# One low half of a weight split moves from VectorE to GpSimd, in four pieces between the inverse roots

### What is the reference?

```python
def rms_norm(x, w):
    x32 = x.astype(F32)
    y = x32 * lax.rsqrt(jnp.mean(x32 * x32, axis=-1, keepdims=True) + EPS)
    return (y * w.astype(F32)).astype(x.dtype)

def dilated_attention_mixer(h, w_in, q_norm, k_norm, w_out):
    proj = h @ w_in
    ...

def reference(x, pool_norm, ..., att_norm, att_w_in, ...):
    h = rms_norm(x, pool_norm[0])
    x = x + pool_mixer(h, pool_w_in[0], pool_w_group[0], pool_scale[0], pool_w_out[0])
    h = rms_norm(x, att_norm[0])
    x = x + dilated_attention_mixer(h, att_w_in[0], att_q_norm[0], att_k_norm[0], att_w_out[0])
    return x
```

### What does the change do?

VectorE's `weight_low(0)` is taken out of `norm_x(1)`. GpSimd makes the same low half in four pieces of 128 x 512: two after the inverse root of tile 2, two after that of tile 3, and then goes on with the roots of tiles 4 to 7. The last piece raises `a_lo`; VectorE waits for it before its own `weight_low(1)`, so that the counts keep their order.

```diff
@@ -1128,6 +1128,16 @@
                 inverse_roots(layer, *range(TB))
+            def first_weight_low(parts):
+
+                pool.wait_ge(a_hi, 1)
+                for part in parts:
+                    i, at = part // 2, slice(512 * (part % 2), 512 * (part % 2) + 512)
+                    last = nc.gpsimd.tensor_tensor(weight(0, True)[:, i, at], weight_source(0)[:, i, at],
+                                                   weight(0, False)[:, i, at].bitcast(F32), ALU.subtract)
+                if 3 in parts:
+                    last.then_inc(a_lo, 1)
+
             def third_sum(g):
                 pool.wait_ge(z_ready, GB * g + 2)
@@ -1148,7 +1158,11 @@
                     third_sum(g)
                 for c in range(GB):
                     diff_low(g + 1, c)
-            norm_x(1)
+            inverse_roots(1, 0, 1, 2)
+            first_weight_low((0, 1))
+            inverse_roots(1, 3)
+            first_weight_low((2, 3))
+            inverse_roots(1, *range(4, TB))
             for z in range(16 * len(ROTATED)):
                 pool.wait_ge(a_sq, HALF * (z + 1))
                 nc.gpsimd.tensor_scalar(qvar[:, z % 4, :], qss[:, z % 4, :], 1.0 / HD, EPS, ALU.mult,
@@ -1818,7 +1832,6 @@
                 add(3)
                 scale(2)
                 lows(0)
-                weight_low(0)
                 add(4)
                 lows(1)
                 scale(3)
@@ -1832,6 +1845,7 @@
                 scale(6)
                 lows(4)
                 scale(7)
+                dve.wait_ge(a_lo, 1)
                 weight_low(1)
                 weight_sum(0, 1)
                 lows(5)
```

### What did one profiled run look like?

How to read it: one execution, slowest core, us unless ns; L and a number is a source line. 1 busy time by engine, 2 the same in 40 slices (tenths; PEclk the granted TensorE clock), 3 DMA queues, 4 the chain that set the end, 5 groups by cost and what they waited for, 6 DMA issues and landing times.

```text
span 1680.2 us, 23792 instructions
## 1 busy us (share of the span) xinstructions
PE 1656.5 (99%) x8294; PEld 1404.1 (84%) x8294; DVE 1148.6 (68%) x1962; ACT 837.6 (50%) x1948; POOL 269.6 (16%) x292
## 2 busy tenths in 40 slices
PE   8999999999999999999999999999999999999999
PEld 8888888778888878888888888888888889999877
DVE  5885677677985687586868356774468336666575
ACT  6453333432441463475655246573456268885453
POOL 2000000004312100141423013240023000004440
PEclk9999999999999999999999999999999999999999
DMA  6133333484411424332332414332334646767774
GB/s 191 51 125 127 123 102 101 151 321 155 175 49 52 143 103 145 106 120 83 125 117 84 155 61 155 107 114 88 125 112 140 230 165 220 251 212 228 256 264 156
DMA packets 146276, 243.12 MB, mean 145 GB/s; under 512 B 17264, under 2 KB 55152, under 8 KB 145136
## 3 DMA queue, kind: packets, MB, share of 16 engines
q1 hardware_dynamic: 141264, 224.31, 39.9%
q10 hardware_dynamic: 4896, 17.30, 2.8%
HBM read 161.75 MB, written 79.82 MB: 144 GB/s over the span
## 4 chain that ended last, share of the span: by engine, by line
PE 91%; DVE 4%; DMA 2%; issue 1%; ACT 1%; SPq 0%; ACTq 0%; POOL 0%; DVEq 0%
PE pair L1186 26%; PE pair L1188 26%; PE pair L1187 26%; PE pair L1509 4%; PE pair L1481 3%; PE pair L1439 3%; PE pair L1489 2%; DMA ubuf<-diff_spill 1%; DMA raw<-in_pool_w_out_dram 1%; PE pair L1207 1%; DMA xs<-in_x_dram 0%; DMA raw<-in_pool_w_in_dram 0%; DVE w L1586 0%; DVE w L1669 0%; DVE hTl L1757 0%
## 5 line engine op out<-in xcount | busy, mean ns | idle before, releaser
L1186 PE MATMUL pair<-w,turnh 128*128 128x512 f32 x640 | 249.0, 389 | 0.0
L1187 PE MATMUL pair<-w,turnh 128*128 128x512 f32 x640 | 249.0, 389 | 0.0
L1188 PE MATMUL pair<-w,turnl 128*128 128x512 f32 x640 | 249.0, 389 | 0.0
L1186 PE MATMUL pair<-w,hTh 128*128 128x512 f32 x544 | 214.0, 393 | 2.2 <-DVE xs L1675 2.2
L1188 PE MATMUL pair<-w,hTl 128*128 128x512 f32 x544 | 212.0, 390 | 0.0
L1187 PE MATMUL pair<-w,hTh 128*128 128x512 f32 x544 | 211.7, 389 | 0.0
L2591 ACT ACTIVATE both<-pair 128x512 f32<-128x512 f32 x160 | 94.3, 592 | 177.8 <-PE pair L1188 166.9
L2089 DVE TENSOR_TENSOR both<-pair,both 128x512 f32<-128x512 f32 x120 | 81.5, 686 | 112.0 <-PE pair L1188 111.4
L2602 ACT ACTIVATE dump<-both 128x128 f32<-128x128 f32 x384 | 119.4, 311 | 64.0 <-DVE both L2089 51.4
L1186 PEld LDWEIGHTS pair<-w,turnh 128*128 128x128 f32 x640 | 120.1, 188 | 25.0
L1187 PEld LDWEIGHTS pair<-w,turnh 128*128 128x128 f32 x640 | 120.1, 188 | 25.0
(11 more groups left out here) (241 smaller groups left out, 3819.1 us busy)
## 6 DMA issues: line engine op xcount, KB each, us to landing
part_spill<-both SPq DMA_DIRECT2D x160, 256.0 KB, 3.6
both<-part_spill SPq DMA_DIRECT2D x22, 1024.0 KB, 6.6
raw_z<-in_att_w_in_dram SPq DMA_DIRECT2D x20, 1024.0 KB, 5.3
raw<-in_pool_w_in_dram SPq DMA_DIRECT2D x32, 512.0 KB, 5.7
raw<-in_att_w_in_dram SPq DMA_DIRECT2D x10, 1024.0 KB, 6.2
raw_u<-in_att_w_in_dram SPq DMA_DIRECT2D x10, 1024.0 KB, 5.7
diff_spill<-ubuf SPq DMA_DIRECT2D x16, 512.0 KB, 2.6
stage<-gate_spill SPq DMA_DIRECT2D x16, 512.0 KB, 6.1
```

The source lines that it names most:

```text
L1186: nc.tensor.matmul(out, lh, rh, start=first, stop=False, skip_group_check=onto)
L1187: nc.tensor.matmul(out, lh, rl, start=False, stop=False, skip_group_check=onto)
L1188: return nc.tensor.matmul(out, ll, rh, start=False, stop=last, skip_group_check=onto)
```

### How long did it take before?

| | before |
|---|---|
| time, median of 3 | 1683.63 us (1682.88 to 1683.65) |
| profiled execution, its own time | 1682.04 us |
| its span | 1680.2 us |
| TensorE busy | 1656.5 us, 99% |
| VectorE busy | 1148.6 us, 68% |
| ScalarE busy | 837.6 us, 50% |
| GpSimd busy | 269.6 us, 16% |
| granted TensorE clock | 1.000 |

### What was expected?

TensorE was taken to bound the kernel (99% busy); 1683.6 us before plus 1.6 of lateness gave 1685.2 us, range 1683.3 to 1686.8, with chances faster 0.03, same 0.91, slower 0.06.

### Did it help?

Run time stayed within half a per cent, up by 0.21%.

| | before | after |
|---|---|---|
| time, median of 20 executions each | 1682.89 us (1681.71 to 1684.27) | 1686.27 us (1685.76 to 1687.31) |
| ratio | | 1.0021 (95% interval 1.0015 to 1.0026) |
| profiled execution, its own time | 1682.04 us | 1686.03 us |
| its span | 1680.2 us | 1683.7 us |
| GpSimd busy | 269.6 us | 277.7 us |

The changed kernel is slower by 0.21%, 3.4 us on the medians; the interval lies on both sides of 0.2%. The new lines move the later ones down by 14: `scale` is now L1779, `lows` L1761, `add` L1689, the products L1200 to L1202, and GpSimd's pieces are L1136.

The account below looks back on a forecast made before the run.

Parts of the forecast that it names:

- Where it acts: TensorE's one long wait, crossing from layer 0 to layer 1, for VectorE's last output addition; at most 2.25 us to win.
- Lateness: At the fifth scale: `scale(4)` starts at 589.05 us instead of 587.48, and TensorE's first product of layer 1 comes 1.57 us later.
- Who holds whom: GpSimd is held while a `scale` runs, so piece three starts its work near 584.75; without the hold, 0.25 us later instead of 1.57.
- The order: On GpSimd, root 4 follows pieces three and four: piece four ends near 588.2 us, root 4 near 589.0, then `scale(4)` starts.
- The sum: Whole kernel: 1683.6 + 1.6 = 1685.2 us, no change by the bound of 0.2%.
- The starting point: Time of the whole kernel before the change, taken as 1683.6 us, to which 1.6 was added.
- The slack behind it: VectorE's later work, from which the low half is gone, has slack and returns nothing.

### Why the prediction named the right size of the lateness and missed the rest

The main cause: the low half that left VectorE, now four pieces of 512 columns on GpSimd, came back as time in which VectorE and GpSimd hold each other up. An estimated 2.7 us of such holds lie on GpSimd's way to the inverse root of tile 4: two variances took 1.06 and 1.08 us instead of 0.19, and the last piece 2.28 instead of 1.30. So the last addition ahead of layer 1 came 1.58 us later, and TensorE's longer wait, 3.84 us instead of 2.25, was followed by a stretch at half clock. The kernel went from 1682.89 to 1686.27 us. With the pieces cut from 512 columns to 8, all else kept, it took 1680.89 us, below the 1683.24 us of the kernel before on that chip.

- **Where it acts.** Forecast: the change is worth what it does to TensorE's wait for VectorE's last addition, 2.25 us at most to be won. The place held: no other wait of TensorE grew by more than some 0.5 us, and pieces of 8 columns brought this one down to 1.13 us. But the wait alone is not the price; the clock behind it is a second one, below.
- **Lateness.** Forecast: `scale(4)`, the scaling of tile 4 that stands two additions ahead of layer 1, at 589.05 us and the first product 1.57 us later. Measured: 589.24, and 1.58 us after taking off 0.19 by which the run was behind already. That the two agree so closely is luck: the steps were off, and their errors cancelled. A piece was priced at 1.72 us, half of a 1024-column subtraction in layer 0 (3.45); three of the four took 1.3 to 1.6. The last piece was to end near 588.2 and ended at 587.41. But the variance of tile 4 behind it, priced at 0.19, took 1.08. `scale(3)` was to start 0.5 us earlier and did so by only some 0.15 (583.94 against 583.90, in a run 0.19 behind).
- **Who holds whom.** Forecast: GpSimd is held while a `scale` runs, and the third piece waits so for `scale(3)`. The last piece did (2.28 us), but the third ran first and `scale(3)` waited for it. So the hold goes both ways: `lows(1)`, the subtraction for tile 1, took 2.12 us instead of 1.21 and ended 1.09 us after the piece that had run since before it, and `scale(3)`, issued 0.06 us behind the third piece, took 2.31 instead of 1.27. An addition with one operand in PSUM ran its usual 1.21 us beside a piece. The Trainium skill's page "SBUF — State Buffer" (section "Who interferes with whom") says that a VectorE instruction with two SBUF inputs contends with a GpSimd instruction that reads SBUF and that issue order decides which of them blocks; these rows agree with it.
- **The order.** Forecast: the loss comes of the place of root 4, the inverse root of tile 4, behind two pieces. That step failed as a cause. With root 4 moved ahead of them, `scale(4)` had its root in time, and the first product still started at 592.85 us, since now `lows(2)` took 1.97 and `scale(4)` 2.28 us; the kernel took 1686.04 us. In either order, the pieces and VectorE's subtractions and scales did not run side by side.
- **The missing term.** The sum had 1.6 us and nothing for TensorE's clock. After the 3.84 us wait the granted clock was 0.52 from 594 to 597.5 us, the lower of its two levels (1.2 instead of 2.4 GHz), and TensorE took 4.40 us from the first product to the next turning of rows, where it had taken 2.87. With that wait filled by matmuls whose result nothing reads, the product started as late (592.71 us), the clock stayed at 1.00, and the kernel took 1684.49 us. With GpSimd untouched and 1.82 us more work on VectorE, TensorE waited 4.17 us and the clock fell to 0.52 as well. The Trainium skill's page "TensorE: Matmul & The Clock Gate" (section "Part 1: The HAM clock gate") says that the gate follows how busy the array has lately been and knows only half and full rate; the 0.52 and 1.00 here fit that.
- **How much of the clock is new.** One profile of before, at 1.00 throughout, made the wait look free of this. Of 42 executions of the kernel before 23 have a mean clock of 0.999 and spans longer by 1.3 to 1.6 us; of the changed kernel all 20 have 0.999 or 0.998. If those 23 fell at this same wait, which no profile shows, before paid in about half of its executions and the change adds about the other half. An estimate of the new part is some 1 us, the growth of the median span from 1681.35 to 1683.95 us less the 1.58 of lateness.
- **Outside the span.** Another 0.57 us lies in no row: the time less the span is 1.80 us before and 2.37 after. It is 2.30 with pieces of 8 columns too, and 1.80 where only VectorE's work was lengthened. So it is there in every kernel with the change, whatever the pieces' length; which part of the change brings it was not tried, and its cause stays open. The three terms, 1.6, 1.0 and 0.6, make 3.2 us of the 3.4 measured, the second of them being a rest.
- **The starting point.** Forecast: 1685.2 us, that is 1.6 more than before. Measured: 1686.27, only 1.1 above the forecast, but 3.4 more than before. That the time came nearer than the change is luck: the sum started from 1683.6, the median of three executions, and the median of twenty is 1682.89.
- **The slack behind it.** Forecast: VectorE's later work gives nothing back. That held: no wait of TensorE further on shrank by more than a few tenths.

### What carries over to other kernels?

Before work is moved to GpSimd, list what VectorE does in the same microseconds: where those instructions read two tiles of SBUF, as the subtractions and scales here do, the move may buy no overlap: in this kernel each of the two engines' chains took on the other's length. Price a wait of TensorE by the clock after it as well as by its length, and look at the clock of all executions, since one profile may show only one of two outcomes.

### What did the runs show of the hardware that was not expected?

A VectorE instruction held by GpSimd does not show its hold as idle time: it is issued, counts as busy, and is merely long (2.12 us for 1.21, 2.31 for 1.27). The busy share and the idle columns therefore hide the hold; the longest duration against the usual one of the same form shows it. And a TensorE wait of 2.25 us left the clock at 1.00 in the profile, while waits of 3.74, 3.84 and 4.17 us were each followed by a stretch well below it (0.70, 0.52 and 0.52 over 594 to 597.5 us).
